# Decode attention over a paged cache: a page as 128 partitions of one token, in place of 32 partitions of four tokens

### What does this kernel compute?

```python
DEC_BATCH, PAST_LEN, PAGE_SIZE, MLA_HEADS, KV_LORA, QK_ROPE = 8, 4096, 128, 8, 256, 32

def mla_paged_attn(q_nope, q_rope, ckv, krope, w_uk, w_uv, cache_ckv, cache_krope, page_table):
    B, L, H, _ = q_nope.shape
    past_ckv = cache_ckv[page_table].reshape(B, -1, KV_LORA)
    past_kr = cache_krope[page_table].reshape(B, -1, QK_ROPE)
    T = past_ckv.shape[1]
    q_lat = jnp.einsum('blhd,chd->blhc', q_nope, w_uk)
    s_past = (jnp.einsum('blhc,btc->bhlt', q_lat, past_ckv)
              + jnp.einsum('blhr,btr->bhlt', q_rope, past_kr)).astype(jnp.float32) * ATTN_SCALE
    ...
    p = jax.nn.softmax(jnp.concatenate([s_past, s_new], axis=-1), axis=-1).astype(ckv.dtype)
    o_lat = (jnp.einsum('bhlt,btc->blhc', p[..., :T], past_ckv)
             + jnp.einsum('bhls,bsc->blhc', p[..., T:], ckv))
    return jnp.einsum('blhc,chd->blhd', o_lat, w_uv)
```

### Which lines change?

Each page is written to its slot of the group with one token on each of the 128 partitions, 1152 bytes each, in place of 32 partitions with four tokens each. The loads, their order, their engines and their semaphores, and everything that reads the groups, stay as they are.

```diff
             for m, page in enumerate(found):
-                n = first + m
-                dst = group_pages(at)[32 * (n % 4):32 * (n % 4) + 32, n // 4 * 4:n // 4 * 4 + 4, :]
-                eng.dma_start(dst, cache[bass.ds(page, 1), :, :].rearrange("a (p s) w -> (a p) s w", s=4)).then_inc(page_sw[at % RING3] if name == "pool" else page_in[at % RING3], 16)
+                eng.dma_start(group_pages(at)[:, first + m, :], cache[bass.ds(page, 1), :, :].rearrange("a p w -> (a p) w")).then_inc(page_sw[at % RING3] if name == "pool" else page_in[at % RING3], 16)
```

### Where does the old version spend its time?

How to read it: one execution, slowest core, us unless ns; L and a number is a source line. 1 busy time by engine, 2 the same in 40 slices (tenths; PEclk the granted TensorE clock), 3 DMA queues, 4 the chain that set the end, 5 groups by cost and what they waited for, 6 DMA issues and landing times. The chain is left out here.

```text
span 1582.9 us, 26802 instructions
## 1 busy us (share of the span) xinstructions
PE 1363.7 (86%) x9613; PEld 1090.6 (69%) x9613; DVE 982.5 (62%) x1354; ACT 640.8 (40%) x872; POOL 215.4 (14%) x322
## 2 busy tenths in 40 slices
PE   4989999897688877878789973899999999937997
PEld 4989999777344445444578863788888888825885
DVE  5456555663577756555244445788888888746653
ACT  5221434320466611101231201777777777642221
POOL 6000221051100032222000000000000000013210
PEclk9999999797799978889689985999999999967999
DMA  5121111275995056896362211579666999935410
GB/s 186 31 80 41 57 68 54 100 277 158 279 368 126 1 146 155 190 205 152 101 221 106 95 79 67 166 288 343 212 235 243 334 404 404 376 136 203 160 67 40
DMA packets 107225, 275.20 MB, mean 174 GB/s; under 512 B 23601, under 2 KB 26162, under 8 KB 106802
## 3 DMA queue, kind: packets, MB, share of 16 engines
q1 hardware_dynamic: 86754, 200.64, 38.5%
q0 software_dynamic: 17200, 61.63, 12.3%
q10 hardware_dynamic: 3168, 11.54, 1.8%
HBM read 214.34 MB, written 58.38 MB: 172 GB/s over the span
## 5 line engine op out<-in xcount | busy, mean ns | idle before, releaser
L399 PE MATMUL pb<-xH,wH 128*128 128x344 f32 x432 | 142.6, 330 | 26.2 <-DVE wL L858 10.8
L400 PE MATMUL pb<-xL,wH 128*128 128x344 f32 x432 | 140.3, 325 | 0.0
L401 PE MATMUL pb<-xH,wL 128*128 128x344 f32 x432 | 140.1, 324 | 0.0
L2498 DVE TENSOR_TENSOR downL<-raw_down,downH 128x2048 fp32r<-128x2048 f32 x44 | 98.9, 2288 | 44.5 <-ACT downH L2400 44.5
L2400 ACT CAST gateH<-raw_gate 128x2048 fp32r<-128x2048 f32 x44 | 83.9, 1911 | 67.5 <-PE pb L2333 41.4
L2498 DVE TENSOR_TENSOR gateL<-raw_gate,gateH 128x2048 fp32r<-128x2048 f32 x44 | 100.5, 2287 | 16.8 <-ACT gateH L2400 16.8
L1642 DVE STREAM_TRANSPOSE pgT<-pages 128x2304 f32<-128x2304 f32 x32 | 82.1, 2574 | 43.4 <-DMA pages<-in_cache 39.1
L399 PEld LDWEIGHTS pb<-xH,wH 128*128 128x128 f32 x432 | 83.1, 192 | 28.7 <-issue 10.8
L1497 PE MATMUL pb<-pgT,q 32*8 32x256 f32 x2304 | 79.6, 419 | 25.2 <-issue 13.1
L2498 DVE TENSOR_TENSOR upL<-raw_up,upH 128x2048 fp32r<-128x2048 f32 x44 | 100.3, 2282 | 1.0 <-ACT upH L2400 1.0
L2400 ACT CAST upH<-raw_up 128x2048 fp32r<-128x2048 f32 x44 | 81.7, 1904 | 16.4 <-PE pb L2333 16.4
(11 more groups left out here) (440 smaller groups left out, 3272.3 us busy)
## 6 DMA issues: line engine op xcount, KB each, us to landing
raw_gate<-in_w_gate SPq DMA_DIRECT2D x32, 1024.0 KB
raw_up<-in_w_up SPq DMA_DIRECT2D x32, 1024.0 KB, 7.8
raw_down<-in_w_down SPq DMA_DIRECT2D x32, 1024.0 KB, 7.1
pages<-in_cache SPq DMA_DIRECT2D x144, 144.0 KB, 7.0
y_d<-yzero POOLq DMA_DIRECT2D x4, 4096.0 KB, 31.6
pages<-in_cache POOLq DMA_DIRECT2D x112, 144.0 KB, 7.0
y_d<-yo ACTq DMA_DIRECT2D x22, 512.0 KB, 4.2
wraw_p<-in_w_blk SPq DMA_DIRECT2D x18, 512.0 KB
```

Source lines behind the costliest of these rows:

```text
L399: pe.matmul(out, wh, xh, start=first, stop=False)
L400: pe.matmul(out, wh, xl, start=False, stop=False)
L401: return pe.matmul(out, wl, xh, start=False, stop=last)
L2498: dve.tensor_tensor(part(low_[w], c), part(raw[w], c), part(high[w], c).bitcast(F32), ALU.subtract).then_inc(S(w + "_low"), 1)
```

### How fast was the old version?

| | us |
|---|---|
| time, median of 3 runs (lowest to highest) | 1584.83 (1582.21 to 1589.65) |
| profiled execution, its own time | 1584.53 |
| span of the profiled execution | 1582.9 |
| TensorE busy in the span | 1363.7 (86%) |
| exponentials of the eight decode requests (L1595 `pexp`) start at | 595.97, 615.60, 639.14, 663.14, 684.30, 711.06, 733.86, 753.71 |
| GpSimd's issue of one page load (32 packets), mean | 0.493 |
| GpSimd's issue of a load of 516 KB over 128 partitions (L672), mean | 0.659 |

### What happened to the run time?

The edit saved 1.7% of the run time.

| | before | after |
|---|---|---|
| time, median (lowest to highest), us | 1584.67 (1582.21 to 1589.65), 4 runs | 1560.34 (1559.78 to 1561.23), 4 runs |
| span of the profiled execution, us | 1582.9 | 1559.6 |
| exponentials of the eight requests start at, us | as shown ahead | 593.47, 613.97, 633.31, 652.79, 671.14, 689.12, 707.68, 726.05 |
| a page load, from issue to landing, median us | 7.0 | 3.7 |
| GpSimd's issue of one page load, us | 0.493 | 0.538 |

The changed kernel takes 0.9833 of the time of before, 95% interval 0.9807 to 0.9859: 24.3 us less.

The account below looks back on a forecast made before the run. Page loads set the decode pace; once faster, compute is the floor. Six requests fall from 138 us to 118 to 123, saving 15 to 20, less some for GpSimd: 16 us, so 1568 us, range 1555 to 1586.

Parts of the forecast that it names:

- the quarter of the partitions halves the rate, and the packet size does not: Paged decode page loads: 222 GB/s is low because each page goes into one quarter of the partitions, reaching half the ports.
- 60 to 70 ns a packet, so 265 to 305 GB/s: Decode page loads after the change: estimated time per 1152 B packet, giving 15 to 18 us of loads a request.
- the requests run at the pace of the loads because the pages are waited for: Decode requests from the third on: VectorE waited 39.1 us for pages, weight loads behind it 14.8 us for turned pages.
- TensorE's work stays as it is, and the floor is 19.6 to 20.5 us a request: Decode stage: compute work unchanged and the new limit, so six requests fall from 138 us to 118 to 123.
- GpSimd's longer issue: Decode page loads: GpSimd issues a little longer per page, losing some of the 15 to 20 us saved, leaving 16.
- The way to slower, 95 ns a packet whatever its size,: Decode page loads: four packets take 380 ns, a request 24.3 us, time near 1600 us; slower by over 0.5% had 0.11.

### Why was the prediction right, and where it was wrong?

The prediction said 1568 us, 1555 to 1586, and faster; the change took the kernel from 1584.67 to 1560.34 us, ratio 0.9833 (0.9807 to 0.9859). The main cause is the place of a page in SBUF. On 32 neighbouring partitions the loads run at 226 GB/s while the DMA engines are busy, over all 128 at 310, and the six decode requests between the second exponential and the eighth took 112.1 us in place of 138.1. The slow loads cost that time mostly by idle time of TensorE that no recorded wait explains and by a lower clock, and only in the smaller part by the wait for pages.

- **That the quarter of the partitions halves the rate, and the packet size does not:** right as to the place, not as to the half. 226 GB/s is 0.73 of the 310 that the spread loads reached, and not half of it. With the large packets kept and the page put on every fourth partition, the loads ran at 323 GB/s and the kernel took 1554.0 us; with 32 neighbours kept and the small packets of the change, 230 GB/s and 1583.97 us. By the Trainium skill, page "SBUF — State Buffer", section "Door 1: The DMA port swizzle", a block of 64 partitions reaches no more ports than 32. Pages on a block of 64 ran at 244 GB/s and on every second partition at 319, which agrees but for the 8% that the block has over 32 neighbours.
- **60 to 70 ns a packet, so 265 to 305 GB/s:** close; at 310 GB/s over 16 engines a packet of 1152 bytes takes 59 ns.
- **That the requests run at the pace of the loads because the pages are waited for:** this step failed. With the loads as before but nobody waiting for a page (requests 1 to 7 computed from the pages of request 0), the kernel still took 1582.99 us (the kernel before beside it 1586.97); with the same edit on the changed layout, 1554.9 us. The slow loads cost time without being waited for. As the traces read, they fill the DMA engines, the 16 KB packets that bring TensorE its next instructions come late among them, and TensorE stands still. Of the 26 us that the six requests gained, 9.9 are such gaps (12.6 to 2.7 us of idle time without a recorded wait) and 6.3 are TensorE's wait for transposed pages (11.5 to 5.2 us); 12.4 are matmuls that took less time, and 2.6 more went to waits for ScalarE. That these gaps are late instructions is seen in the times of the packets and in the places of the gaps, which lie whole multiples of 127.5 matmuls apart; it was not tried by itself.
- **That TensorE's work stays as it is, and the floor is 19.6 to 20.5 us a request:** mis-sized. The matmuls are the same 2384, but they took 97.5 us in place of 109.9, because the granted clock over these six requests rose from 0.89 to 0.97; one matmul of the weighted sum takes 379 ns in the median and 634 at the longest in both kernels. After a gap of 4.02 us the clock had been 0.52. Some 4 of these 12.4 us may be luck of the profiled execution: three other kernels that spread the pages had clocks of 0.91 to 0.94, and matmuls of 100.9 to 101.9 us. The floor was read from a request at a clock of 0.78; the six took 18.7 us each, and with that term the predicted saving is too small by some 6 to 11 us (118 to 123 us against 112.1).
- **Two stretches that it left out** nearly cancel, by luck: up to the first exponential 4.8 us were gained, and behind the last one 4.2 us were lost, all in the same 164 matmuls, at a granted clock of 0.60 in place of 0.79.
- **GpSimd's longer issue:** 0.538 us in place of 0.493, less than the 0.659 us that it was compared with. TensorE's account of the six requests closes without it: busy time, waits for pages and for ScalarE, and gaps make 112.2 of 112.1 us.
- **The way to slower, 95 ns a packet whatever its size,** did not happen.

So the time fell in the range while one of the two reasons was wrong, and that is luck in part: the wait for pages and the gaps in TensorE shrink together when the loads get faster, and the wait was the one that had a name in the profile.

### What carries over to other kernels?

Spread a load into part of SBUF over the partitions, by a stride if not over all of them: these loads of 144 KB ran at 323 GB/s on 32 partitions at a stride of four, where 32 neighbours gave 226. When DMA engines are full, look at idle time of the compute engines that no wait explains, beside the waits for data, and at the clock behind it; before crediting a wait with the gain, take the wait away and leave the traffic.

### What did the runs show that was not expected?

- With pages on 32 neighbouring partitions TensorE lost 12.6 us in six requests, and 21.2 us where no page was waited for, to gaps that end 1.3 to 1.75 us after a 16 KB packet of instructions landed.
- Taking 39.1 us of VectorE's waits for pages out of the chain, with the loads kept as before, saved about 4 us (ratio 0.9965, 0.9938 to 0.9992).
- All kernels that spread a page ran at 310 to 323 GB/s while the DMA engines were busy, with packets of 1152, 2304 or 4608 bytes, and not at the 400 GB/s of the expert stage. What sets this second limit stays open.
